# A new order of the first blocks of each layer, with the first loads cut smaller, in a two-layer hybrid encoder trunk

**Profiler page.** How to read it: one execution, slowest core, us unless ns; L and a number is a source line. 1 busy time by engine, 2 the same in 40 slices (tenths; PEclk the granted TensorE clock), 3 DMA queues, 4 the chain that set the end, 5 groups by cost and what they waited for, 6 DMA issues and landing times.

```text
span 1768.3 us, 29121 instructions
## 1 busy us (share of the span) xinstructions
PE 1732.4 (98%) x10584; PEld 1532.4 (87%) x10584; DVE 1444.2 (82%) x1740; ACT 1227.5 (69%) x1537; POOL 46.7 (3%) x71
## 2 busy tenths in 40 slices
PE   8999999999899999999999999999999999999998
PEld 7989999999899899978878888888888888788786
DVE  5688876555568896679889899899899898998997
ACT  4477755444437875468788778877878787887785
POOL 1021000000002100000000000000000000000000
PEclk8899999999989999999999999999999999999999
DMA  8445544555434444369999999999999999999994
GB/s 309 130 141 166 173 162 166 186 190 191 146 125 141 150 149 153 134 224 370 358 334 374 339 350 375 336 351 370 345 357 369 326 362 378 320 369 351 342 371 163
DMA packets 206381, 470.58 MB, mean 266 GB/s; under 512 B 8048, under 2 KB 12448, under 8 KB 206304
## 3 DMA queue, kind: packets, MB, share of 16 engines
q1 hardware_dynamic: 203504, 462.89, 74.0%
q0 software_dynamic: 2688, 6.54, 1.5%
q10 hardware_dynamic: 112, 0.08, 0.0%
HBM read 468.42 MB, written 1.06 MB: 265 GB/s over the span
## 4 chain that ended last, share of the span: by engine, by line
PE 92%; DVE 3%; ACT 2%; issue 2%; DMA 0%; ACTq 0%; SPq 0%; DVEq 0%
PE bank L1326 28%; PE bank L1328 28%; PE bank L1327 28%; DVE wlo L835 2%; PE bank L1616 1%; PE bank L1604 1%; PE bank L1468 1%; PE bank L1499 1%; ACT whi L732 1%; PE bank L1484 1%; PE bank L1437 1%; PE bank L1642 0%; PE bank L1643 0%; PE bank L1421 0%; DVE merged L875 0%
## 5 line engine op out<-in xcount | busy, mean ns | idle before, releaser
L835 DVE TENSOR_TENSOR wlo<-raw,whi 128x1024 fp32r<-128x1024 f32 x878 | 1037.4, 1222 | 222.7 <-ACT whi L524 148.2
L732 ACT ACTIVATE whi<-raw 128x1024 fp32r<-128x1024 f32 x672 | 696.0, 1062 | 130.8 <-PE bank L1328 130.7
L1326 PE MATMUL bank<-whi,act 128*128 128x512 f32 x1344 | 531.0, 395 | 9.6 <-DVE wlo L835 7.8
L1328 PE MATMUL bank<-whi,act 128*128 128x512 f32 x1344 | 524.0, 390 | 0.0
L1327 PE MATMUL bank<-wlo,act 128*128 128x512 f32 x1344 | 523.8, 390 | 0.0
L1326 PEld LDWEIGHTS bank<-whi,act 128*128 128x128 f32 x1344 | 252.4, 188 | 67.4 <-DVE wlo L835 15.5
L1328 PEld LDWEIGHTS bank<-whi,act 128*128 128x128 f32 x1344 | 252.3, 188 | 53.4
L524 ACT ACTIVATE whi<-raw 128x1024 fp32r<-128x1024 f32 x206 | 214.1, 1056 | 119.8 <-PE bank L1328 118.7
L1327 PEld LDWEIGHTS bank<-wlo,act 128*128 128x128 f32 x1344 | 252.7, 188 | 50.1
L1326 PE MATMUL bank<-hhi,whi 128*128 128x256 f32 x960 | 281.0, 293 | 0.0
L1327 PE MATMUL bank<-hlo,whi 128*128 128x256 f32 x960 | 275.7, 287 | 0.0
(11 more groups left out here) (193 smaller groups left out, 1324.1 us busy)
## 6 DMA issues: line engine op xcount, KB each, us to landing
raw<-in_moe_w SPq DMA_DIRECT2D x336, 1024.0 KB, 7.0
raw<-in_w_in SPq DMA_DIRECT2D x50, 1024.0 KB, 5.2
raw<-in_ffn_w SPq DMA_DIRECT2D x33, 1024.0 KB, 5.1
raw<-in_w_o SPq DMA_DIRECT2D x8, 1024.0 KB, 5.2
raw<-in_wb_w_out SPq DMA_DIRECT2D x4, 1024.0 KB, 5.1
raw<-in_na_w_out SPq DMA_DIRECT2D x4, 1024.0 KB, 5.2
raw<-in_conv_w_out SPq DMA_DIRECT2D x4, 1024.0 KB, 5.3
bias<-bias_scratch POOLq DMA_DIRECT2D x16, 192.0 KB, 4.8
```

Source lines behind the costliest of these rows:

```text
L732: sc.activation(whi[:, s * PIECE:(s + 1) * PIECE], raw[:, r:r + PIECE], ACT.Copy).then_inc(hi_ready, 1)
L835: dv.tensor_tensor(wlo[:, w], raw[:, r:r + PIECE], whi[:, w].bitcast(F32), ALU.subtract).then_inc(lo_ready, 1)
L1326: pe.matmul(out, ahi, bhi, start=first, stop=False, skip_group_check=True)
L1328: return pe.matmul(out, alo, bhi, start=False, stop=last, skip_group_check=True)
```

**Timings so far.**

| | us |
|---|---|
| median of 3 runs | 1771.3 (1769.59 to 1771.67) |
| the profiled execution | 1770.11 |
| its span, first to last instruction | 1768.3 |
| PE busy in it | 1732.4 (98%) |
| DVE busy | 1444.2 (82%) |
| ACT busy | 1227.5 (69%) |

**Reference program.**

```python
for layer in range(DEPTH):                    # DEPTH = 2
    h = rmsnorm(x, attn_norm_g[layer])        # x * rsqrt(mean(x*x)) * gain
    z = h @ w_in[layer]                       # 1024 -> 6400 columns
    za, zbq, zbk, zbv, zc, zg = jnp.split(z, SPLITS, axis=-1)
    a, g = jnp.split(za, 2, axis=-1)          # in conv_mixer: v = a * sigmoid(g),
    y_a = ...                                 # then depthwise conv of 31 taps, layernorm, silu, w_out
    y_b = window_attention(zbq, zbk, zbv, ...) @ wb_w_out[layer]
    y_c = neighbourhood_attention(zc, ...) @ na_w_out[layer]
    merged = sig(g_A) * y_a + sig(g_B) * y_b + sig(g_C) * y_c
    x = x + merged @ w_o[layer]
    hf = rmsnorm(x, ffn_norm_g[layer])
    x = x + (swiglu(hf, w1, w3, w2) if layer == 0 else moe_swiglu(hf, ...))
```

**Modification.** In both layers block `a` comes before `bkv`, and `a` multiplies the lifted x, as `g` does. Since the lifted x is not divided by the root, the gates of `g` are multiplied by `rb` once more after the sigmoid (a new DVE instruction of 128 x 1024 in `norm`). Step "norm" is split: "rb" is the copy of the spread root, "norm" makes h. In the list, "spread" comes after the first piece of `a`, "rb" after it, "evac" of `g` after the second piece of `a`, and "norm" behind that. The squares and their sum come after the second piece of `g` in both layers; in layer 0 the second and third step of `g` split fewer pieces ahead, and "tables" comes after "evac" of `g`. The sums and the roots of the keys of `bkv` move from `a` into `bq`, their spread and norm before and behind "evac" of `bq`.

The two blocks f1 and f3 of the dense feed-forward exchange PSUM pairs, and with that all blocks of layer 1 exchange pairs too. In both halves of the last block `f2_5`, ACT and DVE split weights through the second piece of the next `g` only; in the kernel before, the second half went through the third.

`xT` is loaded in four transfers and the first weight chunk in two, in turn. The gains (32 of the 400 parameter columns) go by ACT's queue, the other parameters behind the second chunk, and the three tables by POOL's queue. Tiles are lifted two at a time, each pair behind its own transfer. The matmuls on zeros go from 30 to 22.

```diff
@@ -81,7 +81,7 @@
-    w = [("g", "w_in", 0, 8, 512, 512), ("bkv", "w_in", 0, 8, 1536, 256), ("a", "w_in", 0, 8, 0, 512),
+    w = [("g", "w_in", 0, 8, 512, 512), ("a", "w_in", 0, 8, 0, 512), ("bkv", "w_in", 0, 8, 1536, 256),
@@ -102,6 +102,8 @@
+LAST_F2 = (0, f"f2_{len(FFJ) - 1}")
@@ -131,7 +133,7 @@
-    _p = {"f1": 0, "f3": 1}.get(_key[1][:2], None)
+    _p = {"f1": 1, "f3": 0}.get(_key[1][:2], None)
@@ -168,19 +170,22 @@
-        first = do("lift0", "rms1") + do("quart0", "g") + do("quart1", "g") + do("lift1", "rms1") + sums + do("tables", "t5")
+        first = (do("piece0", "rms1") + do("quart0", "g") + do("piece1", "rms1") + do("quart1", "g") + do("piece2", "rms1")
+                 + do("piece3", "rms1"))
...
-        first = do("lift0", "rms1") + do("lift1", "rms1") + do("quart0", "g") + sums + do("quart1", "g")
-    first += (do("sumsq0", "rms1") + do("roots", "rms1") + do("quart2", "g") + do("spread", "rms1") + do("quart3", "g")
-              + do("norm", "rms1") + do("evac", "g"))
+        first = do("lift0", "rms1") + do("lift1", "rms1") + do("quart0", "g") + do("quart1", "g")
+    first += (sums + do("quart2", "g") + do("sumsq0", "rms1") + do("roots", "rms1") + do("quart3", "g")
+              + do("quart0", "a") + do("spread", "rms1") + do("rb", "rms1") + do("quart1", "a") + do("evac", "g")
+              + (do("tables", "t5") if l == 0 else []) + do("norm", "rms1") + do("quart2", "a") + do("quart3", "a")
+              + do("evac", "a"))
...
-    return (first + blk("bkv") + blk("a", *do("sums", "bks"), *do("roots", "bks"))
-            + do("spread", "bks") + do("norm", "bks") + blk("bq") + blk("cq", *do("sums", "bqs"), *do("roots", "bqs"), *attend(0),
+    return (first + blk("bkv") + do("half0", "bq") + do("sums", "bks") + do("roots", "bks") + do("half1", "bq")
+            + do("spread", "bks") + do("evac", "bq") + do("norm", "bks") + blk("cq", *do("sums", "bqs"), *do("roots", "bqs"), *attend(0),
@@ -193,7 +198,7 @@
-             + [("quart2", (0, "f1_0")), ("spread", (0, "rms2")), ("quart3", (0, "f1_0")), ("norm", (0, "rms2")),
+             + [("quart2", (0, "f1_0")), ("spread", (0, "rms2")), ("quart3", (0, "f1_0")), ("rb", (0, "rms2")),
@@ -320,7 +325,7 @@
-        x_loaded = [sem(f"x_loaded{i}") for i in range(2)]
+        x_loaded, gain_loaded, raw_first = [sem(f"x_loaded{i}") for i in range(4)], sem("gain_loaded"), sem("raw_first")
@@ -423,20 +428,28 @@
-                sp.dma_start(xT[:, i * 1024:(i + 1) * 1024], A["xT"][:, i * 1024:(i + 1) * 1024]).then_inc(x_loaded[i], 16)
+                sp.dma_start(xT[:, i * 512:(i + 1) * 512], A["xT"][:, i * 512:(i + 1) * 512]).then_inc(x_loaded[i], 16)
...
-            sp.dma_start(par[:, :], A["par"]).then_inc(par_loaded, 16)
...
+                    if c == 0:
+                        v, w = slot_view(0, rows), weight_view(src, l, k, rows, c0, ncol)
+                        sp.dma_start(v[:, 0:2], w[:, 0:2]).then_inc(raw_first, 16)
+                        load_x(1)
+                        sp.dma_start(v[:, 2:4], w[:, 2:4]).then_inc(raw_loaded[0], 16)
+                        load_x(2)
+                        load_x(3)
+                        c = 1
+                        continue
...
-                    if c == 1:
-                        load_x(1)
+                    if c == 2:
+                        sp.dma_start(par[:, 2 * DEPTH * KT:], A["par"][:, 2 * DEPTH * KT:]).then_inc(par_loaded, 16)
@@ -476,6 +489,9 @@
+            pool.dma_start(onehot, A["onehot"]).then_inc(tab_loaded, 16)
+            pool.dma_start(emask, A["emask"]).then_inc(tab_loaded, 16)
+            pool.dma_start(table, A["t5_rel_bias"]).then_inc(tab_loaded, 16)
@@ -516,7 +532,9 @@
-                if p % 2 == 0:
+                if p == 0:
+                    sc.wait_ge(raw_first, 16)
+                if p == 1 or p > 1 and p % 2 == 0:
@@ -546,12 +564,12 @@
-            def lift(key, half):
-                for k in range(4 * half, 4 * half + 4):
+            def lift(key, ks):
+                for k in ks:
...
-                        sc.wait_ge(x_loaded[half], 16)
-                        sc.wait_ge(par_loaded, 16)
+                        sc.wait_ge(x_loaded[k // 2], 16)
+                        sc.wait_ge(gain_loaded, 16)
@@ -560,7 +578,7 @@
-                        sc.wait_ge(x_loaded[half], 16)
+                        sc.wait_ge(x_loaded[i], 16)
@@ -568,15 +586,16 @@
-                    return
-                aux_done.wait(sc, (key[0], key[1] + "'0"))
-                rb_ready.fire(sc.activation(rms_of[key], auxbank((key[0], key[1] + "'0"))[:, 0:S], ACT.Copy), key)
-                if key == (0, "rms2"):
...
+            def rms_spread(key):
+                aux_done.wait(sc, (key[0], key[1] + "'0"))
+                rb_ready.fire(sc.activation(rms_of[key], auxbank((key[0], key[1] + "'0"))[:, 0:S], ACT.Copy), key)
@@ -681,13 +700,21 @@
-                        lift(key, int(kind[-1]))
+                        lift(key, range(4 * int(kind[-1]), 4 * int(kind[-1]) + 4))
+                    elif kind.startswith("piece"):
+                        lift(key, range(2 * int(kind[-1]), 2 * int(kind[-1]) + 2))
+                    elif kind == "tables":
+                        sc.wait_ge(par_loaded, 16)
...
+                    elif kind == "rb":
+                        rms_spread(key)
...
-                    elif key == (0, "g") and kind in ("quart0", "quart1"):
-                        split_through(1)
+                    elif key == (0, "g") and kind in ("quart0", "quart1", "quart2"):
+                        split_through((0, 1, 3)[int(kind[-1])])
+                    elif key == LAST_F2 and kind.startswith("half"):
+                        split_through(pieces((1, "g"))[1])
@@ -714,11 +741,9 @@
+            sc.dma_start(par[:, 0:2 * DEPTH * KT], A["par"][:, 0:2 * DEPTH * KT]).then_inc(gain_loaded, 16)
...
-            sc.dma_start(onehot, A["onehot"]).then_inc(tab_loaded, 16)
-            sc.dma_start(emask, A["emask"]).then_inc(tab_loaded, 16)
-            sc.dma_start(table, A["t5_rel_bias"]).then_inc(tab_loaded, 16)
@@ -863,6 +886,9 @@
+                    act_evac.wait(dv, (l, "g"))
+                    v = gates[:, 0:PIECE].rearrange("p (m t) -> p m t", t=S)
+                    own(dv.tensor_tensor(v, v, rb.unsqueeze(1).broadcast_to([P, 4, S]), ALU.mult))
@@ -1091,12 +1117,16 @@
-                        if key == (0, "rms1"):
-                            dv.wait_ge(par_loaded, 16)
...
-                    elif key == (0, "g") and kind in ("quart0", "quart1"):
-                        split_through(1)
+                    elif kind.startswith("piece"):
+                        dv.wait_ge(gain_loaded, 16)
+                        for k in range(2 * int(kind[-1]), 2 * int(kind[-1]) + 2):
+                            lift(key, k)
+                    elif key == (0, "g") and kind in ("quart0", "quart1", "quart2"):
+                        split_through((0, 1, 3)[int(kind[-1])])
+                    elif key == LAST_F2 and kind.startswith("half"):
+                        split_through(pieces((1, "g"))[1])
@@ -1353,7 +1383,7 @@
-                    elif name == "g" or name[0] == "f":
+                    elif name in ("g", "a") or name[0] == "f":
@@ -1555,7 +1585,7 @@
-            for _ in range(30):
+            for _ in range(22):
...

```

**Outcome.** The kernel now needs 1.5% less time.

The changed kernel takes 1745.0 us (median of 4 runs, 1739.42 to 1746.12) against 1770.93 us for the kernel before in the same session. The ratio is 0.9848, 95% interval 0.9826 to 0.9870. The prediction said 1740, range 1733 to 1753. The profiled execution took 1744.78 us.

A forecast was written before the change was run, and what follows sets the result against it. PE was taken as the bound, by how long it stands still and how slowly its clock runs. Gains of 15.0 + 1.2 + 14.5 = 30.7 us off 1771.3 gave 1740.6, forecast as 1740, range 1733 to 1753.

The forecast's parts named there:

- The start: Layer 0 loads: smaller transfers and other queues let the first piece of `g` start at 9.5, gaining 2.1 us.
- The rival by which the loads bring nothing: Start of layer 0: first piece still starts at 11.6 or up to 12.3, time 1743 us; chance 0.07.
- Layer 0: `g`, `a` and `bkv` done at 45.9 instead of 61.4: gain 15.0 us from earlier start, less idle and clock.
- 2.8 and 7.4: Layer 0 clock gains in us: 2.8 from the slow stretch within `g`, 7.4 from the one of 17.0 us.
- Feed-forward: Start of the dense feed-forward: `f1_0` starts at once on the other PSUM pair, gain 1.2 us.
- Layer 1: Start of layer 1: x updated under `f2_5`, less idle, `bkv` done at 504.0 instead of 519.0; gain 14.5 us.
- `bkv` then takes 8.4 at full clock: Layer 0, after about 0.8 us of PE idle: `bkv` runs in 8.4 us with the clock full.
- The prediction's own sign of being wrong: Forecast wrong if the clock falls before `bkv`, or an idle time over 3 us stands in either layer start.
- the one at 277.27 and the ones in 754 to 762: PE idle times in the kernel before, 1.38 us and 3.1 us in pieces, that did not cost the clock.
- one fall before `bkv`: Rival: the clock falls before `bkv` in one layer, costing about 7.4 us, 1748; once or twice, chance 0.10.
- every burst behind an idle time cold: Rival: the clock falls at all four idle times in the layer starts, costing 20.4 us, 1760; chance 0.03.
- four idle times forecast: PE idle times left in the layer starts: 2.5 and 0.8 us in layer 0, 1.7 and 1.8 in layer 1.

The follow-up runs named there:

- undo_loads: Changed kernel with the loads, their queues and semaphores as in the kernel before, steps in pairs of tiles kept: 1747.3 us, ratio 0.9858 to the kernel before.
- old_order: Changed kernel with only the order of blocks and steps as in the kernel before, `bkv` before `a`, no second gates multiplication: 1763.5 us, ratio 0.9966.
- fill_layer1: Changed kernel plus seven float32 matmuls on constants between `a` and `bkv` in layer 1, all waits kept: 1740.0 us, ratio 0.9822.
- undo_f2_split: Changed kernel with ACT and DVE again splitting through the third piece of the next `g` in `f2_5`'s second half: 1745.7 us, ratio 0.9866.
- double_gates0: Changed kernel with the second gates multiplication done twice in layer 0, the extra one into an unread scratch tile: 1748.2 us, ratio 0.9865.
- undo_pairs: Changed kernel with f1, f3 and all layer 1 blocks back on the PSUM pairs of the kernel before: 1741.9 us, ratio 0.9859.
- gates_late: Changed kernel with the new gates multiplication moved from the head of "norm" to the read-out of `a`: 1736.4 us, ratio 0.9805.

**Why the prediction held, and where it did not.**

**The start.** Forecast 9.5 for the first piece, measured 9.73. The gains landed 4.6 us after issue on the other queue, and the first lift started at 5.40, forecast 5.6:

```profile
5.40 0.91 ACT L575 ACTIVATE act<-xT,par 128x256 fp32r<-128x256 f32 x2 [2.70 <-DMA par<-in_par]
...
L744 ACTq DMA_DIRECT2D par<-in_par x1: 418/418/418, 0.7 to 0.7; - x1
...
DMA to landing us min/median/max: 4.6/4.6/4.6
```

The rival by which the loads bring nothing falls with undo_loads (2.0 us). The 16 KB of gains let ACT begin 1.2 us earlier than all 200 KB of parameters did. The Trainium skill, DMA: Bandwidth & Descriptors, "Rules for kernel authors", has it that transfers under 64 KB are mostly overhead and that other queues add no bandwidth. The trace agrees with the first part, as the 16 KB took 4.6 us to land and the first 256 KB of x, issued at the same time, 4.4. What the prediction drew from the rule for this rival, that the start would stay, did not come. The gains were issued 0.5 us earlier than the parameters were and landed 0.7 us sooner after issue; undo_loads takes back their size, their queue and the order of issues together, so which of these did it is not shown.

**Layer 0.** Forecast 15.0, measured 15.3. Both idle times were sized too long, 2.5 against 1.61 before the third piece and 0.8 against 0.42 before `bkv`. So the idle times brought 3.2 us; by the prediction's own figures they would have brought 2.2, where it wrote 2.4. The start brought 1.9, and what is left for the clock, 10.2, is what 2.8 and 7.4 make.

**Feed-forward.** Forecast 1.2, measured 1.0; the sum of squares was late by 0.35 and not 0.2.

**Layer 1: the step that failed.** Forecast 14.5, measured 7.7. The idle times were again sized too long (1.7 against 0.55, and 1.8 against 1.46), and DVE's update came under `f2_5` as said. The step that failed is "`bkv` then takes 8.4 at full clock", which the prediction worked out for layer 0 and used again in layer 1: it took 14.8 us, from 477.43 to its read-out at 492.19. The prediction's own sign of being wrong, a fall of the clock before `bkv`, has come for this layer. The prediction had weighed idle times of up to 1.8 us as harmless, by the one at 277.27 and the ones in 754 to 762. Those stand between other matmuls than those of `bkv`. Its own rival, one fall before `bkv`, had 1748, and a fall once or twice had a chance of 0.10; in the changed kernel, by the times and mean clocks of its four runs, it came in three. The case that the prediction set beside the Trainium skill, TensorE: Matmul & The Clock Gate, "HAM oscillation — how this bites in real kernels", every burst behind an idle time cold, did not come: of the four idle times forecast, one had a slow stretch behind it. One fall was priced at 7.4 us and measured 7.8. In the terms of the sum: 30.7 us were forecast, layer 1 gave 6.8 less, the feed-forward 0.2 less, layer 0 0.3 more, and the first scores, which stood at nothing, 1.6 more. That is 25.6, and the medians differ by 25.9. The measured 1745.0 lies in the range because the range took in one fall before `bkv`, and it lies nearer to 1740 than it would have without the idle times sized too long and the luck at the scores.

**What stays open.** Why the same idle time of 1.46 to 1.47 us costs the clock in one execution and not in the next is not shown. Before a block of wide matmuls a fall was as uncertain but shorter. The 1.38 us before `f1_0` left the clock full in both traces that have them. Before the third piece of `g`, 2.56 and 2.60 us (before, old_order) were followed by 6.8 us of slow clock, and 2.16 and 2.37 us (fill_layer1, undo_f2_split) by none; in undo_loads 2.20 us before the first piece were followed by 3.4 us. The price is the 2.8 us of the prediction or less, against 7.8 before `bkv`. That `bkv` does not bring the clock back by itself is seen in every trace here in which it fell: it came back only in the block behind, after 17.1 us in six cases and after 13.7 us in the seventh, undo_loads. That it is the narrow matmuls that fail to do so is likely and not shown, as no run changed their width.

**What to carry to other kernels.**

A short idle time of TensorE can cost several times its length if the work behind it does not bring the clock back (here 7.8 us for 1.46), so sum idle times and slow stretches separately, and look at what kind of work follows each. Before adding an instruction to a chain that TensorE waits for, ask whether the instruction is needed there: the new multiplication, 1.23 us, moved behind the chain gave 8.6 us. When a kernel's times have levels, judge an edit of 1 to 6 us at its place in the trace and not by the medians.

**What was not expected of the hardware.**

A fall of the clock at `bkv` was a matter of chance at idle times of about 1.5 us: seen at 1.46 (changed kernel, layer 1) and 1.68 us (double_gates0, layer 0), again at 1.46 in undo_loads, and not at 1.46 us in undo_pairs or at 1.47 us in double_gates0 and undo_f2_split, all in layer 1. At 0.42 us it was not seen in any profile, at 2.57 to 2.83 us in all (old_order and the kernel before). Fourteen short matmuls in place of the idle time were enough to keep it at 2.4 GHz.

The clock also fell where the profile shows no idle time of PE. In gates_late it did so at the first scores, behind 16 matmuls of 2 columns:

```profile
63.15 1.84 PE L1466 MATMUL bank<-con,sq 128*128 128x2 f32 x16
64.92 2.14 PE L1497 MATMUL bank<-qk 64*128 64x256 f32 x8
...
65.80:69.20 3.40, 3.40 (x16) 2.66 (x13) 2.83 (x5) 1.73 (x2) 1.69 (x3) 0.50 0.27 87
```

The same work kept the full clock in the profiled execution of the changed kernel. The fall cost 0.8 us. So a list of idle times alone does not find every place where the clock can fall.
